# Gaps between SBUF buffers resized, so that matmul operands share one address residue modulo 512 bytes

### What is the reference?

```python
    mix = jnp.concatenate([_rms(a), _rms(p), _rms(f)], axis=-1) * mix_g.astype(jnp.float32)
    h = h + mix.astype(h.dtype) @ w_out
    v = _rmsnorm(h, norm2_g)
    gu = v @ w_gate_up
    gate, up = gu[..., :D_FF], gu[..., D_FF:]
    return h + (jax.nn.silu(gate) * up) @ w_down
```

### Which lines change?

Four sizes of gap buffers change; no instruction does. One gap of 112 floats (448 bytes per partition) is new ahead of `w_rest_hi/lo`. The gap ahead of `act_hi` grows by 32 floats (128 bytes). The next one grows by 64, so that `act_lo`, and with it `h_odd` and `final`, moves by 96 floats (384 bytes), and the last gap shrinks by those 96, so that what follows stays in place.

Counted from the sizes of the buffers, each padded to 32 bytes, modulo 512 bytes: `w_rest_hi/lo` lay 64 bytes beyond `v_hi/lo` and now lie at the same residue, as `w_panel_hi/lo` did already. `act_hi` lay 384 and `act_lo` 128 bytes beyond `gu_hi/lo`; both now lie at the same residue as these. A slot of any of these rings is a multiple of 512 bytes, and so is a 128x128 piece. The gate/up products keep their addresses.

```diff
@@ outproj
         stage = sb("stage", [P, NT, D])
+        sb("gap_before_rest", [P, 112])
         w_hi2, w_lo2 = (sb(n, [P, KD - RING, D], F32R) for n in ("w_rest_hi", "w_rest_lo"))
@@ swiglu
         a_raw = sb("act_raw", [P, SLOTS, UNIT])
         junk = sb("y_junk", [P, D])
-        sb("gap_after_junk", [P, FREED * 4 * HM - RING_SIZE - D])
+        sb("gap_after_junk", [P, FREED * 4 * HM - RING_SIZE - D + 32])
         a_hi = sb("act_hi", [P, SLOTS, UNIT], F32R)
         y_tile = sb("y_tiles", [P, 2, D])
-        sb("gap_after_y_tiles", [P, V_FORM - FREED * 4 * HM - RING_SIZE - 2 * D])
+        sb("gap_after_y_tiles", [P, V_FORM - FREED * 4 * HM - RING_SIZE - 2 * D - 32 + 96])
         a_lo = sb("act_lo", [P, SLOTS, UNIT], F32R)
         h_odd = sb("h_odd", [P, 2, PAIRS[1][1], D])
         gf = sb("final", [P, D])
-        sb("gap_after_final", [P, V_FORM - RING_SIZE - 2 * PAIRS[1][1] * D - D])
+        sb("gap_after_final", [P, V_FORM - 96 - RING_SIZE - 2 * PAIRS[1][1] * D - D])
```

### What does the profiler show before the change?

One profiled execution on the slowest core, in us unless ns is written; L12 is line 12 of the kernel. 1 busy time (PEld: TensorE's weight loads), 2 busy tenths in 40 slices (PEclk: granted clock), 3 DMA queues, 4 the chain that ended last, 5 costly groups with the idle time before them and its releaser, 6 DMA issues. The chain is left out here.

```text
span 2523.3 us, 32442 instructions
## 1 busy us (share of the span) xinstructions
PE 2420.1 (96%) x11786; PEld 2151.9 (85%) x11786; DVE 1500.5 (59%) x2280; ACT 871.0 (35%) x1454; POOL 352.5 (14%) x509
## 2 busy tenths in 40 slices
PE   6999999788999899999999999999999999999997
PEld 4887888687888799999999999899999788888886
DVE  4443545546555575556856556755555765686764
ACT  4121211133232343333433333433333333544543
POOL 0110110006344001111111110111111000200101
PEclk9999999887999999999999999999999999999999
DMA  5656862355254546677576665455555776686873
GB/s 179 218 130 169 214 197 63 97 188 181 101 199 163 187 151 221 221 224 201 177 226 214 214 190 162 159 181 178 182 174 166 251 227 192 220 286 219 269 220 135
DMA packets 214569, 476.14 MB, mean 189 GB/s; under 512 B 27089, under 2 KB 64499, under 8 KB 205982
## 3 DMA queue, kind: packets, MB, share of 16 engines
q1 hardware_dynamic: 186813, 342.21, 41.8%
q0 software_dynamic: 27616, 132.11, 17.5%
HBM read 379.12 MB, written 164.31 MB: 215 GB/s over the span
## 5 line engine op out<-in xcount | busy, mean ns | idle before, releaser
L80 PE MATMUL gu_bank<-v_form_hi_sb,gu_hi_sb 128*128 128x428 f32 (+1 forms) x1848 | 661.7, 358 | 18.8 <-DVE gu_lo_sb L1883 7.5
L81 PE MATMUL gu_bank<-v_form_lo_sb,gu_hi_sb 128*128 128x428 f32 (+1 forms) x1848 | 659.5, 357 | 0.0
L82 PE MATMUL gu_bank<-v_form_hi_sb,gu_lo_sb 128*128 128x428 f32 (+1 forms) x1848 | 659.1, 357 | 0.0
L1783 ACT ACTIVATE gu_hi_sb<-unit_raw_sb 128x512 fp32r<-128x512 f32 x462 | 285.9, 628 | 361.7 <-PE gu_bank L82 360.5
L1883 DVE TENSOR_TENSOR gu_lo_sb<-unit_raw_sb,gu_hi_sb 128x512 fp32r<-128x512 f32 x462 | 311.2, 686 | 156.9 <-ACT gu_hi_sb L1783 156.9
L80 PEld LDWEIGHTS gu_bank<-v_form_hi_sb,gu_hi_sb 128*128 128x128 f32 x1848 | 348.2, 188 | 37.8 <-issue 12.8
L82 PEld LDWEIGHTS gu_bank<-v_form_hi_sb,gu_lo_sb 128*128 128x128 f32 x1848 | 348.6, 189 | 11.3
L81 PEld LDWEIGHTS gu_bank<-v_form_lo_sb,gu_hi_sb 128*128 128x128 f32 x1848 | 348.6, 189 | 10.5
L80 PE MATMUL gu_bank<-gu_hi_sb,act_hi_sb 128*128 128x512 f32 x770 | 304.8, 396 | 2.5 <-issue 2.5
L82 PE MATMUL gu_bank<-gu_hi_sb,act_lo_sb 128*128 128x512 f32 x770 | 304.9, 396 | 0.0
L81 PE MATMUL gu_bank<-gu_lo_sb,act_hi_sb 128*128 128x512 f32 x770 | 304.8, 396 | 0.0
(11 more groups left out here) (210 smaller groups left out, 3299.0 us busy)
## 6 DMA issues: line engine op xcount, KB each, us to landing
unit_raw_sb<-gu_sums SPq DMA_DIRECT2D x264, 256.0 KB, 4.1
unit_raw_sb<-w_gu_q SPq DMA_DIRECT2D x198, 256.0 KB, 2.8
gu_sums<-w_gu_q POOLq DMA_DIRECT2D x24, 1408.0 KB, 14.2
unit_raw_sb<-down_sums SPq DMA_DIRECT2D x132, 256.0 KB, 3.5
act_raw_sb<-act_forms SPq DMA_DIRECT2D x154, 192.0 KB, 3.7
unit_raw_sb<-w_down_q SPq DMA_DIRECT2D x99, 256.0 KB, 3.3
act_raw_sb<-act_forms SPq DMA_DIRECT2D x77, 256.0 KB, 4.1
down_sums<-w_down_q POOLq DMA_DIRECT2D x12, 1408.0 KB, 13.3
```

The lines of the kernel that those rows point to most:

```text
L80: pe.matmul(out, w[0], x[0], start=first, stop=False, skip_group_check=True)
L81: pe.matmul(out, w[0], x[1], start=False, stop=False, skip_group_check=True)
L82: return pe.matmul(out, w[1], x[0], start=False, stop=last, skip_group_check=True)
L1783: act.activation(w_hi[:, s, :], raw[:, s, :], ACT.Copy).then_inc(w_hi_made, 1)
```

### How long did it take before?

| | us |
|---|---|
| time, median of 3 runs (lowest to highest) | 2522.96 (2516.85 to 2528.02) |
| span of the profiled execution | 2523.3 |
| TensorE matmuls busy (PE) | 2420.1 (96%) |
| weight loads busy (PEld), which overlap the matmuls | 2151.9 (85%) |
| VectorE (DVE), ScalarE (ACT), GpSimd (POOL) busy | 1500.5, 871.0, 352.5 |
| down projection: 3 x 770 matmuls of 512 columns, mean of one | 0.396 |
| output projection on `w_rest`: 3 x 160 matmuls of 512 columns, mean of one | 0.389 to 0.395 |
| output projection on `w_panel`: 3 x 160 matmuls of 512 columns, mean of one | 0.411 to 0.416 |

### Did it help?

The kernel now needs 0.62% less time.

With the change the kernel takes 2508.09 us (median; 2502.25 to 2509.97) against 2522.44 us before, a ratio of 0.9938 (95% interval 0.9927 to 0.995): faster by 0.6%, or 14.4 us. The profiled execution's span goes from 2523.3 to 2506.3 us.

The account below looks back on a forecast made before the run. TensorE was taken to bound the kernel where the change acts; 14.8 us from the down projection and 0.9 us from w_rest, 15.7 us off 2523.0, gave 2507.3 us, predicted as 2507 us, range 2499 to 2520.

Parts of the forecast that it names:

- TensorE alone sets the end there: In the down projection, TensorE matmuls fill all 300 of 300 us, so the pace of matmul starts sets the end.
- The sum: 2,310 down projection matmuls times 6.4 ns, 14.8 us, plus 480 on w_rest times 1.8 ns, 0.9 us: 15.7 us off.
- The distance between the operands is the cause: Down projection operands 384 and 128 bytes apart modulo 512 take 233.3 ns a matmul; w_panel, at one residue, 226.9 ns.
- The pace falls steadily with the distance: Time per 512-column matmul falls with residue distance: 233.3 ns in the down projection, 228.7 on w_rest (64 bytes), 226.9 on w_panel.
- The rival, that traffic of the other engines slows TensorE: Down projection pace comes from heavier DMA, VectorE and ScalarE traffic; nearly nothing changes, about 2522 us; chance of same 0.28.
- Slower: The outcome that the whole kernel takes longer after the change than its 2523.0 us before; chance 0.04.

### Why was the prediction right?

2507 us were forecast and 2508.09 measured. The main cause of the 0.6% is shown: in the down projection the distance modulo 512 bytes between the stationary operand (`act_hi`, `act_lo`) and the moving one (`gu_hi`, `gu_lo`) sets the pace at which matmuls start, 233.3 ns apart before and 226.7 ns after, and 2,310 matmuls times 6.6 ns are the 15.3 us by which that stage shrank.

- *TensorE alone sets the end there.* Right: of 300 us in the middle of the down projection it was busy in all 300, before and after, and it was idle for 2.5 us ahead of the stage in both. So the whole gain in pace reached the end; what follows the start of the last matmul did not change (15.3 us in both, by chance the same number).
- *The sum: 6.4 ns on 2,310 matmuls and 1.8 ns on 480, 15.7 us.* Right: 15.3 and 1.0 us in the trace. It held because both ends were measured, the pace before in the stage itself and the pace at distance 0 on other buffers of the same kernel, with the same shape and clock (512 columns, 1.00). That the pace at distance 0 carries over from the output projection to the down projection was an assumption, and it held.
- *The distance between the operands is the cause.* Right, and the experiments hold it against three rivals. If a common residue of an operand's high and low part were enough, the kernel with both parts of the stationary operand 384 bytes beyond the moving one would have kept the gain; it took 2522.09 us, as before the change. If the stationary or the moving operand's own address counted, moving would show it: with both operands moved by 128 bytes together the kernel took 2506.79 us, with the moving operand alone moved by 128 bytes 2522.36 us. The moving operand lies at one residue in these two, and in the slower one the stationary operand lies where it was fast.
- *The pace falls steadily with the distance.* This step was wrong, and it did not enter the sum. At 256 bytes the down projection ran at 226.7 ns (2508.21 us), and with the moving operand 64 bytes beyond the stationary one at the full 233.3 ns (2522.96 us), where a steady rule gives more than 233 and about 229. The three points that it was drawn from (0, 64 and 128 bytes) came from two stages, and the one at 64 did not carry over from w_rest.
- *The rival, that traffic of the other engines slows TensorE.* It fell: after the change VectorE was busier in those 300 us (205 us against 201), and the pace was the faster one.
- *Slower had a chance of 0.04.* It did not come: the granted clock was 1.00 in those 300 us before and after, and 0.97 and 0.98 in what followed. At the start of the stage it was 0.50 for 3.41 us in both kernels, from 1968.70 us on before and from 1967.01 us on after, behind the 2.5 us in which TensorE was idle. Behind the 2.65 us in which it was idle at 1598.67 us in the kernel before, the clock stayed at 1.00.

Why the distance matters stays open. Before and after the change the recorded load takes 188 ns, while the idle time between loads shrinks by about 6.6 ns each. With `act_lo` alone put 128 bytes out of place the kernel took 2519.4 us, and two of three matmuls were slow: the one beside which `act_lo` is loaded (233 ns), but also the one that uses `act_lo` (234 ns), beside which a well-placed operand is loaded; the third stayed at 227 ns. So the place of the operand loaded beside a matmul is not all that counts.

### What carries over to other kernels?

Where TensorE is busy all the time, read the pace from the distance of starts, not from busy shares or a matmul's duration, and compare it for equal shapes between stages: 229 or 233 against 227 ns, all at a granted clock of 1.00, was the whole find. For a product in fp32r with 512 moving columns, whose rings and pieces are multiples of 512 bytes, try the same address modulo 512 bytes for both operands, the weight side's high and low part both (256 bytes apart was equally fast here, 226.7 ns; 64, 128 and 384 were not, 228.7 to 233.3 ns). Other shapes need their own trial: among the gate/up products, with 428 columns, pieces 32 and 64 bytes apart (192.3 and 192.7 ns) were faster than one 256 bytes apart (193.0 ns). A gap buffer costs no instruction (32,442 before and after); to check such a cause, move both operands together and then one alone.

### What did the runs show of the hardware?

The mean paces hide patterns. Taken to the nanosecond from the starts in the traces, after the change nearly all matmuls of the down projection start 226 or 227 ns apart. The slower mean of 233.3 ns is made up in different ways. Before the change the distances alternate between about 229 and 237 ns; with the moving operand 64 bytes beyond the stationary one nearly all are 232 to 235 ns; with the moving operand alone moved by 128 bytes they go from 228 to 241 ns. On `w_rest` before the change they are 232, 226 and 229 ns after the hi·hi, hi·lo and lo·hi matmul.

In the gate/up products, which the change leaves alone, the pace depends on the distance too, but the good distances are others. There the moving operand's pieces are 1,712 bytes apart, so one run holds many distances; a piece's low part lies 320 bytes beyond its high part modulo 512. Counted from the starts (means of 44 units of 428 columns), the third piece of the sixth form made, whose high part lies 96 bytes beyond the weights, ran at 196.4 ns a matmul before the change, and that of the fourth form, 224 bytes beyond, at 193.8 ns. With the moving operand of the down projection, which here is the stationary one, moved by 128 bytes, the fourth form's piece came to lie 96 bytes beyond, and ran at 196.3 ns. But before the change the first piece of the fifth form, 64 bytes beyond, ran at 192.7 ns and the third piece of the third form, 32 bytes beyond, at 192.3 ns, both faster than the first of the sixth form, 256 bytes beyond, at 193.0 ns.

Three things stay open: whether the period is 512 bytes or less (0 and 256 bytes apart both ran at 226.7 ns in the down projection), why 64 bytes cost a third of the loss on `w_rest` and all of it in the down projection, and why another distance is best with 428 columns.
